# Unused matmuls in TensorE's waits, and row blocks outermost in the first token group, in a hybrid RG-LRU and sparse-attention layer

**Profiler page.** How to read it: one execution, slowest core, us unless ns; L and a number is a source line. 1 busy time by engine, 2 the same in 40 slices (tenths; PEclk the granted TensorE clock), 3 DMA queues, 4 the chain that set the end, 5 groups by cost and what they waited for, 6 DMA issues and landing times.

```text
span 534.7 us, 10117 instructions; the slowest of 8 cores (526.8 to 534.7 us)
## 1 busy us (share of the span) xinstructions
PE 449.1 (84%) x3613; PEld 230.5 (43%) x3613; DVE 266.7 (50%) x586; ACT 389.4 (73%) x505; POOL 231.0 (43%) x206
## 2 busy tenths in 40 slices
PE   1477867878798999999788698798989989899996
PEld 0122423334345447444244354454545545455562
DVE  0467467767762006333442756526566354655334
ACT  2357877777834367999888388587888979788990
POOL 3125544634733689000324426417264543545550
PEclk9996987979969999999789599899999989999999
DMA  6797910210264001032580011121203122212124
GB/s 166 123 284 144 217 53 0 42 39 2 45 113 78 0 2 44 18 70 51 99 198 1 1 50 73 39 80 56 87 20 117 44 80 80 80 42 81 40 80 158
DMA packets 11373, 40.04 MB, mean 75 GB/s; under 512 B 1942, under 2 KB 2326, under 8 KB 10398
## 3 DMA queue, kind: packets, MB, share of 16 engines
q1 hardware_dynamic: 8414, 29.05, 17.4%
q0 software_dynamic: 2912, 10.34, 11.6%
HBM read 39.77 MB, written 8.39 MB: 90 GB/s over the span
## 4 chain that ended last, share of the span: by engine, by line
PE 58%; DVE 17%; ACT 11%; issue 8%; POOL 4%; DMA 2%; DVEq 0%; SPq 0%; ACTq 0%; POOLq 0%
PE ps L637 14%; PE ps L739 9%; PE ps L794 9%; PE ps L758 8%; PE ps L632 7%; PE ps L737 4%; DVE A L997 3%; DVE catT L930 2%; DMA A<-xg 2%; POOL A L1090 2%; DVE small L992 1%; PE ps L598 1%; PE ps L755 1%; ACT A L896 1%; ACT scr L806 1%
## 5 line engine op out<-in xcount | busy, mean ns | idle before, releaser
L896 ACT ACTIVATE A<-ps 128x1024 bf16<-128x1024 f32 (+1 forms) x222 | 213.4, 1031 | 47.7 <-PE ps L739 26.2
L637 PE MATMUL ps<-A 128*128 128x512 bf16 x512 | 123.9, 398 | 16.3 <-DVE A L906 7.0
L758 PEld LDWEIGHTS ps<-vtok,A 128*128 128x128 bf16 x1648 | 72.4, 99 | 58.0 <-issue 28.7
L758 PE MATMUL ps<-vtok,A 128*128 128x65 bf16 x1648 | 78.8, 196 | 11.6 <-DVE A L997 10.0
L637 PEld LDWEIGHTS ps<-A 128*128 128x128 bf16 x512 | 51.2, 101 | 82.3 <-issue 28.6
L739 PE MATMUL ps<-A 128*128 128x512 bf16 x272 | 83.2, 388 | 2.4 <-ACT A L896 1.1
L1109 POOL TENSOR_SCALAR_AFFINE_SELECT A<-A 128x1024 bf16<-128x1024 bf16 x44 | 47.7, 1092 | 73.4 <-ACT A L896 73.4
L990 DVE TENSOR_SCALAR small<-ps 128x8 f32<-128x8 f32 x48 | 7.9, 165 | 84.3 <-PE ps L758 75.0
L737 PE MATMUL ps<-A 68*128 68x512 bf16 x140 | 45.4, 412 | 2.8 <-DVE A L971 1.6
L794 PE MATMUL ps<-A,catT 128*128 128x512 bf16 x128 | 42.8, 402 | 3.1 <-DVE catT L1044 3.1
L939 DVE TENSOR_TENSOR_SCAN catT<-A,catT 128x512 f32<-128x512 f32 x16 | 25.9, 1636 | 34.7 <-POOL catT L1087 34.6
(11 more groups left out here) (105 smaller groups left out, 602.8 us busy)
## 6 DMA issues: line engine op xcount, KB each, us to landing
A<-xg SPq DMA_DIRECT2D x16, 512.0 KB, 10.7
catT<-xn SPq DMA_DIRECT2D x16, 512.0 KB, 3.5
y<-catT SPq DMA_DIRECT2D x16, 512.0 KB, 2.7
A<-w_in POOLq DMA_DIRECT2D x5, 1024.0 KB, 10.6
A<-w_out POOLq DMA_DIRECT2D x1, 2048.0 KB, 20.4
A<-A SPq DMA_DIRECT2D x6, 256.0 KB, 3.9
A<-w1k POOLq DMA_DIRECT2D x1, 1024.0 KB, 11.0
A<-w1v POOLq DMA_DIRECT2D x1, 1024.0 KB, 15.5
```

What stands on the lines that cost most here:

```text
L637: mm = pe.matmul(bank, wv[:, kc, off:off + 128], xb[kc][:, tgs(tg)], start=(kc == 0), stop=(kc == 7))
L758: mm = pe.matmul(OB[:, g * 512 + j * 65:g * 512 + (j + 1) * 65], P[:, c0:c0 + 128], vtok_v[:, 0 if u["kind"] == "s" else 1, u["kt"], g, :] ...
L896: act.activation(PT[u["idx"] % N_PT][ks, :], SB[u["idx"] % 2][ks, :], AF.Exp, scale=0.125)._wait_ge(*p_s.to(u["idx"] + 1)).then_inc(a_e.se ...
```

**Timings so far.**

| | before |
|---|---|
| time, median of 3 runs | 539.36 us (538.14 to 540.28) |
| the profiled execution's own time | 536.09 us |
| its span, slowest core (3) | 534.7 us |
| spans of the 8 cores | 526.8 to 534.7 us |
| mean granted TensorE clock, by core | 0.932 to 0.948 |
| TensorE busy | 449.1 us (84% of the span) |
| ScalarE busy | 389.4 us (73%) |
| VectorE busy | 266.7 us (50%) |
| GpSimd busy | 231.0 us (43%) |

**Reference program.**

```python
h = rms_norm(x, norm_g)
proj = h @ w_in                       # 1024 -> 2840
(lru_x, lru_z, q, k_c, v_c, k_s, v_s, k_w, v_w, nsa_z, gates) = split_columns(proj)
lru = rg_lru(causal_dwconv(lru_x, conv_w, conv_b), ...)   # two gate matmuls, then a scan over time
lru_out = lru * silu(lru_z)
# attention: 8 heads of 64, 2 K/V groups, three branches:
# compressed blocks, the 8 best blocks of 64 keys, a window of 512 keys
nsa_out = nsa_mixer(rms_norm(q), ...) * silu(nsa_z)
x = x + concat([lru_out, nsa_out]) @ w_out
```

**Patch.** Three things are done. `spare` issues matmuls of 128x384 constants whose result nobody reads, into a bank that is free at that place: one after each sum of squares of the first two token groups (seven or nine after the last), five before the first gate of groups 1 to 3, two before the last norm, four before the attention, eight before the second score pair, and three in certain slots of `attn_slots`, none later than the end of the first output projection tile. The lru columns of the first token group are computed with the row blocks outermost (`MX`): four banks are summed side by side, and each row block is waited for by itself. GpSimd issues the load of the lru weights after the first of the four pieces of x has landed, where before it was after the third.

```diff
--- before.py
+++ after.py
@@ -96,7 +96,7 @@
 
 def proj_jobs():
 
-    return [o[1:] for o in tensor_order() if o[0] == "MM"]
+    return [("x", c, 0) for c in range(4)] + [o[1:] for o in tensor_order() if o[0] == "MM"]
 
 
 
@@ -114,8 +114,9 @@
 def tensor_order():
 
 
+
     o = [("SQ", 0, kc) for kc in range(8)]
-    o += [("MM", "x", c, 0) for c in range(4)] + [("GA", 0, 0)] + [("SQ", 1, kc) for kc in range(8)] + [("GA", c, 0) for c in range(1, 4)]
+    o += [("MX",)] + [("GA", 0, 0)] + [("SQ", 1, kc) for kc in range(8)] + [("GA", c, 0) for c in range(1, 4)]
     o += [("MM", "tz", i, 0) for i in range(4)]
     for tg in range(1, 4):
         o += [("MM", "x", c, tg) for c in range(4)]
@@ -308,6 +309,9 @@
                     om_from = t + 2
                     if om[2] == 1 and om[1] + 2 < 16:
                         at(t + 4, ("XL", om[1] + 2))
+
+        if not mine and s_n > 2 and not om_from and not fill and (s_n - pv_n > 2 or held):
+            slots.append(("SP", 3))
         for pv in mine:
             slots.append(("PV", pv))
             if pv["last"]:
@@ -586,6 +590,11 @@
             pos, kind = [k for k, v in ev_of.items() if v == n - N_T][0]
             return g_ad.to(ad_at[(pos, "cws".index(kind))])
 
+        def spare(pe, count, bank):
+
+            for _ in range(count):
+                pe.matmul(bank[:, 0:384], ident, cb[:, 0:384], start=True, stop=True)
+
         def tensor_program(pe):
             pe.wait_ge(*d_c.to(1))
             seen_w, seen_x = set(), 0
@@ -596,6 +605,19 @@
                     if kc == 0 and tg:
                         pe.wait_ge(*a_rs.to(2 * tg - 1))
                     pe.matmul(PS[7], ones, T1[:, (n % 2) * 512:(n % 2 + 1) * 512], start=(kc == 0), stop=(kc == 7))._wait_ge(*a_sq.to(n)).then_inc(p_sq.sem, 1)
+                    if tg < 2:
+                        spare(pe, 1 if kc < 7 else (7, 9)[tg], PS[6])
+                elif o[0] == "MX":
+                    seen_w.add(0)
+                    seen_x = 8
+                    pe.wait_ge(*d_w[0].to(1))
+                    wv = wst[0].rearrange("p (kc c) -> p kc c", kc=8)
+                    for kc in range(8):
+                        pe.wait_ge(*v_xb.to(kc + 1))
+                        for i in range(4):
+                            mm = pe.matmul(PS[i], wv[:, kc, i * 128:(i + 1) * 128], xb[kc][:, tgs(0)], start=(kc == 0), stop=(kc == 7))
+                            if kc == 7:
+                                mm.then_inc(p_pj.sem, 1)
                 elif o[0] == "MM":
                     kind, i, tg = o[1:]
                     gi = WCOL[kind]
@@ -639,6 +661,8 @@
                 elif o[0] == "GA":
                     c, tg = o[1:]
                     m = m_of(c, tg)
+                    if tg and c == 0:
+                        spare(pe, 5, PS[6])
                     if m == 1:
                         pe.wait_ge(*d_cp.to(1))
                     else:
@@ -655,6 +679,9 @@
                         pe.wait_ge(*a_hid.to(4))
                     else:
                         pe.wait_ge(*a_nln.to(m - 2))
+                    if m == 24:
+                        pe.wait_ge(*v_kc.to(1))
+                        spare(pe, 2, PS[7])
                     pe.matmul(PS[norm_bank(m)], blockones, T1[:, (n % 2) * 512:(n % 2 + 1) * 512], start=True, stop=True)._wait_ge(*a_sq.to(n)).then_inc(p_sq.sem, 1)
                 elif o[0] == "C0":
                     pe.wait_ge(*d_w1.to(1))
@@ -699,6 +726,7 @@
                     pe.wait_ge(*a_vc.to(1))
                     pe.matmul(PS[6][0:64, 0:254], blockones[0:64, 0:64], SQC, start=True, stop=True)._wait_ge(*a_kcs.to(1)).then_inc(p_kcn.sem, 1)
 
+            spare(pe, 4, PS[7])
 
             pe.wait_ge(*a_sz.to(16))
 
@@ -726,6 +754,7 @@
                     if kind == "s" and u["first"]:
                         pe.wait_ge(*v_selc.to(2 * sel_at[u["pos"]]))
                     if u["idx"] == 1:
+                        spare(pe, 8, PS[7])
                         pe.wait_ge(*v_nm.to(24))
                     if u["idx"] >= 2:
                         pe.wait_ge(*a_e.to(u["idx"] - 1))
@@ -738,6 +767,8 @@
                         else:
                             mm = pe.matmul(o, Kt[g][:, kt * 128:(kt + 1) * 128], Qg[g][:, qc], start=True, stop=True)
                     mm.then_inc(p_s.sem, 1)
+                elif s[0] == "SP":
+                    spare(pe, s[1], PP)
                 elif s[0] == "PV":
                     u = s[1]
                     P = PT[u["idx"] % N_PT]
@@ -1053,7 +1084,7 @@
                     b = WBUF[gi][0]
                     if gi == 0:
 
-                        pool.wait_ge(*d_x[0][2].to(1))
+                        pool.wait_ge(*d_x[0][0].to(1))
                     elif gi == 4:
                         pool.wait_ge(*d_x[1][2].to(1))
                     elif gi == 1:
```

**Estimate beforehand.** The first 56 us were taken as bound by a chain through x, norm, lru columns, gates and first silu columns, with TensorE nearly always busy afterwards. 3 + 1 + 3 - 1 = 6 us gained gave 533.4 us, range 528.5 to 538.5 us.

**Outcome.** The kernel needs nearly the same time, 0.45% less.

The time fell from 539.65 to 536.77 us (medians of 20 runs each); the ratio is 0.9955, with a 95% interval of 0.9934 to 0.9977, so about 2.4 us were gained. The profiled execution of the changed kernel took 537.78 us, its cores' spans 526.6 to 536.4 us. All ratios and mean spans here leave out executions in a slower state of the chip, in which cores are longer at a lower clock: 2 of the 20 after, and 3 of the 12 of the kernel without the 38 unused matmuls at the attention, whose profiled execution is one of them because of one long core.

A forecast was written before the change was run, and what follows sets the result against it.

The forecast's parts named there:

- 3 us in the first token group: First 56 us: lru matmuls following VectorE block by block end near 26.5 us, 7 us earlier; 3 us of it counted.
- 1 us at the silu columns: First silu columns: they took 8.07 us at a clock of 0.58, where full clock gives 7.07 us; 1 us gained.
- 3 us at the attention's start: Attention's start, 260 to 300 us: slow matmuls at reduced clock cost about 1.5 us on the path in each stretch; 3 us gained.
- 1 us against it at the gates: Five matmuls before each first gate cost about 0.8 us each in groups 2 and 3; 1 us net lost.
- the band of 0.5%: Whole kernel: a time within 0.5% of before, with a chance of 0.21.
- The way in which the time was to end slower: Early weight load delays x and squares by 2 us, unused matmuls block ready scores and values: about 543 us; slower chance 0.09.

**Why the prediction was right on the direction and wrong on the size.**

The forecast was 6 us, from 3 us in the first token group, 1 us at the silu columns, 3 us at the attention's start, and 1 us against it at the gates. The measured ratio of 0.9955 is 2.4 us: 536.77 us lies inside the range of 528.5 to 538.5 us, and 0.45% just inside the band of 0.5% that had a chance of 0.21.

The main cause of the small gain is that nothing came of the first token group and the matmuls at the gates cost more than forecast: the attention began 1.9 us later than before (259.2 against 257.3 us, mean of eight profiled cores), where the forecast had it 3 us earlier. The attention itself took 2.4 us less, where the forecast had 3 us. That leaves 0.5 us for the mean core; the slowest of eight gained more because fewer cores were long (9% instead of 15% at 535 us or more). Of the three kinds of change only the 38 unused matmuls from the last norms on gave something alone, a ratio of 0.9884; the first token group alone gave 1.0010 and the gates' matmuls alone 0.9992. But the parts don't add: the first token group and the gates together, without the 38, gave 0.9928, so that within the full change no gain from the 38 shows in the time. What failed, part by part:

- **The first token group, 3 us from starting the lru columns block by block: nothing.** This is the step that failed most: the forecast let the lru matmuls follow VectorE block by block from 19.3 us and passed 3 us of that on. Two things were overlooked. The first normed row block is there at 18.1 us, but the matmuls start at 20.5 us, when their weights land: the load was issued 3.7 us earlier (8.5 instead of 12.2 us) and landed only 1.2 us earlier (20.3 instead of 21.5 us), its first packets beside x's last. And the forecast held that the first column block comes 1.5 us sooner; it comes 1.9 us later (28.6 against 26.7 us), because with rows outermost all four blocks end together, and the matmuls took 8.75 us where 7.07 us were counted. Behind that block stand the convolution, GpSimd's first rounding, the issue of the silu weights' load (32.6 against 31.1 us) and, in TensorE's own list, group 1's sums of squares. Those sums end where they ended before (38.6 us; 38.3 us in the changed kernel with columns outermost), and the first silu begins at 49.0 us against 49.2 us. Alone, this part gave 1.0010 (0.9974 to 1.0046).
- **1 us from the clock at the silu columns: nothing.** The clock from 38 to 46 us rose from 0.56 to 0.90 (mean of the cores), but the half clock (the time at 0.5 of full speed) only moved: from 20 to 60 us there were 10.9 us of it, before 9.8 us. The silu columns, for which 7.07 us were forecast, took 8.3 us, before 8.2 us.
- **The attention's start, 3 us: the mechanism held, the size at that place was half.** Half clock between its first and its 54th of 222 exponentials fell from 23.8 to 3.4 us, and that stretch got 1.5 us shorter (66.3 to 64.8 us). There VectorE ends most of TensorE's waits (7.6 of 11.5 us on core 0 before), so TensorE's speed sets only a part of the time. That the 38 alone gave twice the 3 us forecast in the time is no proof of this step: most of it came in the late stretch (last point), which the forecast didn't have.
- **The gates, 1 us against it: the sign held, the size was too small.** In the kernels with the five before each first gate the attention starts at 258.8 to 260.0 us, in those without at 257.3 to 258.3 us: 1.5 us. Without the five the full change's ratio is 0.9907 in place of 0.9955. The forecast charged groups 2 and 3 with 0.8 us each; the five stood before a ready gate in group 1 too, and took up to 1.6 us at half clock. It had set some clock gained against them; none shows (31.1 us of half clock ahead of the attention with the five alone, 26.9 us before).
- **What the forecast did not have at all is the half clock late in the attention.** From the 54th to the last exponential a core takes 189.5 us plus 0.45 us per us of half clock in it; cores had 0 to 20.5 us of it. Nothing was changed there, but what is done earlier shifts it: 9.8 us (mean of the cores) before, 8.1 us after, 3.4 us with the 38 alone, 3.8 us with the gates' five alone, 3.4 us with the first token group and the five. This is why the parts don't add: the 38 alone shortened the mean span by 3.8 us, 2.8 us of it in the late stretch; the five alone started the attention 2.7 us later and left the mean span as it was. The granted clocks of all the timed executions bear it out: over the whole span a core has 64.1 us of half clock before, 58.2 us with the five alone, though these have 4.2 us more of it ahead of the attention. Each time it begins at one of four waits of TensorE for VectorE, of 1.0 to 2.0 us; with the 38 alone, and with the five alone, only the last of the four shows it.

The page "TensorE: Matmul & The Clock Gate" of the Trainium skill, in the section "HAM oscillation — how this bites in real kernels", counts half of the time at half clock as lost. The late stretch agrees with 0.45; at the attention's start the trace gives 1.5 us for 20 us, less than a tenth. The page "DMA: Bandwidth & Descriptors" of the Trainium skill, in "Issuing engines are not separate DMA queues", says that all issuers' transfers share the same 16 engines; the load issued 3.7 us sooner that landed 1.2 us sooner agrees.

The way in which the time was to end slower, with the early load holding up x and the squares by 2 us, did not come: the last piece of the first x landed at 13.0 instead of 12.8 us, and the norm of group 0 began at 15.9 instead of 16.1 us.

What stays open: why the clock falls at one of the four late waits on one core and not on another, and why fewer cores are long after the change. That late half clock goes with the span is shown; that the shift of the attention's start decides it was not tried apart, nor were unused matmuls in the four late waits. Each stage figure is one execution of eight cores; the mean spans are of many.

**What to carry to other kernels.**

An unused matmul can pay in a wait that something else ends, and costs in front of ready work: 38 around the waits at the attention's start gave 1.2% alone, 15 in front of ready gates started the attention 1.5 us later. A gain measured alone need not add to others: taken out of the full change, the 38 were not missed. Before unused matmuls are placed, list where the clock falls in the whole kernel; here four waits late in the attention were left as they were. Before an inner loop is turned around to start earlier, look at who takes the first finished block and what stands behind it in every engine's list; four blocks that end together hand the first one over later. And where the metric is the slowest core, compare the spans of all cores and executions, not only the profiled slowest: they told parts apart that differ by half a per cent.

**What the runs showed of the hardware that was not expected.**

Among cores that run the same program, spans differ by up to 10 us in one execution (526.6 to 536.4 us in the profiled one of the changed kernel). Over the 64 profiled cores about half of the difference within a kernel arises ahead of the attention and about half is TensorE's clock late in the kernel: the same instructions took 189.4 to 198.6 us from the 54th to the last exponential, with 0 to 20.5 us at the lower of the two levels, 0.5 of full speed. The clock fell there only at four waits of TensorE of 1.0 to 2.0 us, and at each of them on some cores and not on others. The granted clock showed these two levels alone in all eight profiled kernels, with all eight cores busy and TensorE at 84% of the span before and after. An unused matmul of 384 columns took 0.16 us from one start to the next at full clock and 0.32 us at half.
